# Folded evictions of the second group behind the first split of rows, and later items' weights behind the first gather

## The chip, the cores and the metric

The kernel is written for one Trainium2 chip and runs on one of its cores. The metric is device time in microseconds, the median of several runs. The engines are TensorE (PE; its weight loads have a row of their own, PEld), VectorE (DVE), ScalarE (ACT), GpSimd (POOL) and SyncE (SP). DMAs are issued by SP (queue q1), ACT (q10) and POOL (q0).

## The reference

A trunk of two layers over 1024 tokens of width 1024. Each layer is a token mixer and then a mixture of experts; every part has its own RMS norm and a residual add. Layer 0 mixes with a gated MLP, layer 1 with pooling; the pooling mixer ends in `y = concat(d @ w_group[g]) * scale` and `y @ w_out`. The mixture of experts is

```
g_idx = top 1 of softmax(x @ rg_w + rg_b)              # one of 4 groups
e_idx = top 2 of softmax(x @ re_w + re_b) in the group  # of its 8 experts
gate  = g_w * e_w / sum(e_w)
hid   = silu(xb @ w_gate[e]) * (xb @ w_up[e])           # xb: 128 rows of expert e
out[token] += gate * (hid @ w_down[e])
```

with 32 experts in each layer, inner width 512, all in float32.

## The kernel before

**Products.** Every float32 operand is split in two parts: `hi`, a copy that ACT makes in a rounded form, and `lo`, the rest, which DVE subtracts. PE forms hi·hi, hi·lo and lo·hi, three matmuls for each tile (`three`, lines 612 to 614).

**Items.** The tokens of an expert are dealt in blocks of 128 rows, the items. Item i needs 128 gathered rows (POOL, an indirect DMA from `normed`), their transposes (PE, `x_transposes`, line 842, into banks 4 and 5), the split of the transposed rows (`x_split`, ACT then DVE), eight weight units for gate and up (`gate_up`), SiLU (ACT), the product with up (DVE, `hidden`), its transposes (PE, `h_transposes`, line 878), four weight units for down (`down`) and a scatter of the weighted rows (POOL). A weight unit is 512 KB; SP loads it, ACT makes `w_hi` and DVE `w_lo` in a ring of four. The first three items are written out by hand, and the others run in a loop.

**Start of a mixture.** The router's last tiles, the ranks and the places run on PE and DVE. For items 0 and 1 the row numbers come from two small matmul sums (`first_slots`, then `first_tokens` on DVE, which counts `rt.first`). From item 2 on they come from lists in DRAM: POOL writes an entry of 16 bytes for each token and choice with 16 indirect DMAs (`list_tokens`, 8 for each half of the tokens), waits until all have landed (`rt.listed`), loads the lists' block for an item (`load_ahead`, line 541) and then issues its gather (line 534). POOL's order is: first half of the lists, gather 0, gather 1, second half, wait, `load_ahead`, ..., `gather(2)`. SP's order there is a list too: weights of items 1 and 2 stand in buffers that come free one by one, each behind its own semaphore.

**Folding.** In layer 0 alone, gaps of PE are filled with a product that layer 1's mixer uses, `w_group * scale @ w_out`, in four groups of four 128x512 tiles (`fold`). ACT evicts each tile (`fold_out`) into a staging buffer (`fold_stage`) and stores two tiles with one DMA to `folded` (`fold_store`, line 1101). `g.fold_out` counts evictions, `g.fold_stored` the stores that have landed (16 each). Groups 0 and 1 have the same two staging buffers, both in `bv`; `bv[:, 6144:7168]` is also SiLU's output and `bv[:, 7168:8192]` is the buffer for unit 4 of item 1. So ACT waits for the two stores of group 0 before it evicts group 1, and only then comes `x_split(0)`.

## Time and profile before

| | us |
|---|---|
| median of 3 runs | 2100.59 (2098.88 to 2103.7) |
| the profiled execution | 2105.99 |
| its span | 2104.3 |
| PE busy in the span | 2025.5 (96%) |
| DVE, ACT, POOL busy | 1568.2 (75%), 1363.9 (65%), 360.9 (17%) |

The profiled execution took 1.7 us more than its span. PE is busy for nearly all of it, so what can be won lies in the few stretches in which it waits. A timeline row gives the start in the span, the length, the engine, the line and the operation, how many were merged, and in brackets the idle time ahead of it with what ended it. `issue` there means that the profile shows no releaser. A matmul of 512 columns has a row of about 0.39 us at full clock, and a new one starts every 0.23 us.

### The profile page before, as it was taken

The page shows a single profiled execution, that of the slowest core. Times are in us where ns is not written, and L with a number is a line of the kernel's source. Part 1 is how long each engine was busy: PE and PEld are TensorE (multiplying, and loading weights), DVE is VectorE, ACT ScalarE, POOL GpSimd, SP SyncE. Part 2 cuts the span into 40 slices and gives each one's busy share as a digit, 9 for nine tenths or more (in the row PEclk, how much of TensorE's full clock was granted, in tenths as well). Part 3 has the DMA queues.
Part 4 walks back from the last instruction along what each step waited for, and adds up shares of the span by engine and source line. Part 5 has one row for each costly group of instructions (what it writes and reads, how often), then busy time and mean ns, then how long its engine had stood idle before and what let it go on. Part 6 is the DMA issues. An engine that isn't in the chain of part 4 may idle for free.

```text
span 2104.3 us, 32285 instructions
## 1 busy us (share of the span) xinstructions
PE 2025.5 (96%) x9566; PEld 1677.7 (80%) x9566; DVE 1568.2 (75%) x1878; ACT 1363.9 (65%) x1744; POOL 360.9 (17%) x439
## 2 busy tenths in 40 slices
PE   7999999999998999999999989998799999999996
PEld 6888778888876888888888868887588888888883
DVE  4334453335567999999999986767799999999995
ACT  3442244433446888888888874325588888888884
POOL 1000000000022222222222200001322222222220
PEclk9999999999989999999999999998799999999998
DMA  7332223333459999999999984233989999999996
GB/s 285 94 96 79 82 62 119 97 97 110 150 159 296 344 380 378 387 387 377 375 379 388 389 326 166 94 150 128 266 329 375 381 382 379 375 380 389 391 370 257
DMA packets 166952, 560.15 MB, mean 266 GB/s; under 512 B 31552, under 2 KB 32800, under 8 KB 164848
## 3 DMA queue, kind: packets, MB, share of 16 engines
q1 hardware_dynamic: 138960, 510.72, 65.2%
q0 software_dynamic: 25488, 39.57, 5.4%
q10 hardware_dynamic: 2448, 9.14, 1.1%
q8 instruction: 32, 0.52, 0.1%
q14 instruction: 24, 0.20, 0.0%
HBM read 541.94 MB, written 51.97 MB: 282 GB/s over the span
## 4 chain that ended last, share of the span: by engine, by line
PE 88%; DVE 5%; DMA 4%; ACT 1%; issue 1%; POOL 1%; SPq 0%; another core or an unknown queue 0%; POOLq 0%; ACTq 0%; DVEq 0%
PE bank L612 27%; PE bank L614 27%; PE bank L613 27%; PE bank L842 3%; PE bank L692 1%; PE bank L878 1%; DMA sbias<-y_rows 1%; DVE big L1410 1%; PE bank L681 1%; DVE big L1660 1%; DVE bank L1656 1%; DMA lists<-payload,place 1%; PE bank L731 1%; DMA folded<-big 1%; PE bank L626 0%
## 5 line engine op out<-in xcount | busy, mean ns | idle before, releaser
L612 PE MATMUL bank<-w_hi,a_hi 128*128 128x512 f32 x1944 | 773.4, 398 | 14.0 <-issue 11.0
L614 PE MATMUL bank<-w_hi,a_lo 128*128 128x512 f32 x1944 | 761.3, 392 | 0.0
L613 PE MATMUL bank<-w_lo,a_hi 128*128 128x512 f32 x1944 | 758.6, 390 | 0.0
L1402 DVE TENSOR_TENSOR w_lo<-raw,w_hi 128x1024 fp32r<-128x1024 f32 x372 | 454.7, 1225 | 348.8 <-ACT w_hi L1009 323.7
L1009 ACT ACTIVATE w_hi<-raw 128x1024 fp32r<-128x1024 f32 x372 | 392.8, 1060 | 452.7 <-PE bank L614 436.8
L1402 DVE TENSOR_TENSOR w_lo<-big,w_hi 128x1024 fp32r<-128x1024 f32 x530 | 620.8, 1220 | 30.9 <-ACT w_hi L1009 24.7
L1009 ACT ACTIVATE w_hi<-big 128x1024 fp32r<-128x1024 f32 x530 | 549.4, 1063 | 111.6 <-PE bank L614 92.4
L612 PEld LDWEIGHTS bank<-w_hi,a_hi 128*128 128x128 f32 x1944 | 367.3, 189 | 87.3 <-issue 14.6
L614 PEld LDWEIGHTS bank<-w_hi,a_lo 128*128 128x128 f32 x1944 | 366.2, 188 | 79.3
L613 PEld LDWEIGHTS bank<-w_lo,a_hi 128*128 128x128 f32 x1944 | 367.2, 189 | 73.1
L1402 DVE TENSOR_TENSOR a_lo<-bank,a_hi 128x512 fp32r<-128x512 f32 x227 | 147.6, 684 | 47.0 <-ACT a_hi L1009 40.3
L612 PE MATMUL bank<-a_hi,w_hi 128*128 128x512 f32 x384 | 149.6, 390 | 0.0
L614 PE MATMUL bank<-a_hi,w_lo 128*128 128x512 f32 x384 | 149.4, 389 | 0.0
L613 PE MATMUL bank<-a_lo,w_hi 128*128 128x512 f32 x384 | 149.4, 389 | 0.0
L1009 ACT ACTIVATE a_hi<-bank 128x512 fp32r<-128x512 f32 x227 | 125.2, 595 | 30.9 <-PE bank L842 18.6
L565 POOL DMA_INDIRECT y_rows<-big,metas x65 | 66.2, 1019 | 327.8 <-ACT big L1232 308.1
L612 PE MATMUL bank<-w_hi,y_hi 128*128 128x512 f32 x256 | 102.0, 398 | 4.9 <-DVE big L1660 2.6
L614 PE MATMUL bank<-w_hi,y_lo 128*128 128x512 f32 x256 | 100.6, 393 | 0.0
L613 PE MATMUL bank<-w_lo,y_hi 128*128 128x512 f32 x256 | 100.6, 393 | 0.0
L549 POOL COPY metas<-cols 128x4 int32<-128x4 int32 x61 | 65.5, 1074 | 153.9 <-PE bank L842 151.6
L558 POOL COPY metas<-cols 128x4 int32<-128x4 int32 x63 | 39.4, 625 | 295.1 <-DMA cols<-lists 295.1
L842 PEld LDWEIGHTS bank<-cf,big 128*128 128x128 f32 x520 | 72.6, 206 | 16.0 <-DMA big<-normed,metas 11.2
(199 smaller groups left out, 1746.8 us busy)
## 6 DMA issues: line engine op xcount, KB each, us to landing
big<-in_w_gate SPq DMA_DIRECT2D x260, 512.0 KB, 5.5
big<-in_w_up SPq DMA_DIRECT2D x254, 512.0 KB, 5.6
raw<-in_w_down SPq DMA_DIRECT2D x244, 512.0 KB, 5.5
raw<-in_a_w_in SPq DMA_DIRECT2D x64, 512.0 KB, 3.9
raw<-in_a_w_out SPq DMA_DIRECT2D x32, 512.0 KB, 3.3
big<-y_rows SPq DMA_DIRECT2D x12, 1024.0 KB, 7.4
big<-in_w_down SPq DMA_DIRECT2D x16, 512.0 KB, 11.4
raw<-in_b_w_in SPq DMA_DIRECT2D x16, 512.0 KB, 5.3
```

The lines of the kernel that those rows point to most:

```text
L549: nc.gpsimd.tensor_copy(meta_g, ahead_g).then_inc(M.meta_g, 1)
L558: nc.gpsimd.tensor_copy(meta_s, ahead_s).then_inc(M.meta_s, 1)
L565: pool.indirect_dma_start(out=y_rows[L][:, :], out_offset=bass.IndirectOffsetOnAxis(ap=meta[:, 1:2], axis=0), in_=rows.rearrange("p n f -> ...
L612: pe.matmul(dst, left_hi, right_hi, start=first, stop=False)
L613: pe.matmul(dst, left_hi, right_lo, start=False, stop=False)
L614: return pe.matmul(dst, left_lo, right_hi, start=False, stop=last)
L681: last = pe.transpose(bank[b + k // 4][:, k % 4 * P:(k % 4 + 1) * P], x_res[:, t, k * P:(k + 1) * P], ident)
L692: last = pe.matmul(bank[b][:, 0:LGC], xt[L][t][:, k * P:(k + 1) * P], router[:, k, :], start=k == 0, stop=k == KC - 1)
L731: last = pe.matmul(bank[c % nb][:, t * P:(t + 1) * P], v_all[:, t, c * P:(c + 1) * P], w_s[:, c * P * HEADS // SGU, :], start=True, stop=True)
L842: last = pe.transpose(bank[4 + k // 4][:, k % 4 * P:(k % 4 + 1) * P], rows[:, k // 2, k % 2, :], ident)
L1009: return nc.scalar.activation(dst, src, ACT.Copy)
L1402: return nc.vector.tensor_tensor(dst, src, f32(hi), ALU.subtract)
```

## The change

Six things are edited.

1. The staging buffers of group 1 are now `gain` and `raw[:, 2, :]`. ACT does `x_split(0)` first, then the four evictions of group 1, then waits for the two stores of group 0 and issues the two of group 1. SiLU waits for two stores instead of four. Unit 2 of item 0's down weights goes to `raw[:, 2, :]`, so SP loads it last, behind four stores. POOL's `load_gain` waits for four stores.
2. The fold tiles of group 1 take banks 3, 7, 1, 2 instead of 3, 1, 0, 2, and PE waits for the evictions in three steps (`evicted`) and for `rt.first` ahead of bank 7.
3. SP waits for gather 0 (`M.gathered`) before it loads units 5 to 7 of item 1 and all that follows; the loads of item 2 come in one run.
4. POOL calls `gather(2)` ahead of `scale_by(0)` and `load_gain`.
5. The transposed rows are handed over in halves: `M.x_full` counts twice per item, and `gate_up` waits for the second half at its third unit. `h_transposes(0)` moves from the second to the third unit of `gate_up(1)`.
6. On DVE, `unit(0)` and `list_places` of the second half move behind `first_tokens`.

SP in layer 0 from the stage where the lists are written, before (`big`, `spatial`, `vbias`, `raw` are buffers; gate and up are units of items 1 and 2, `raw<-in_w_down` of item 0):

```order
L341 DMA spatial<-in_w_up 128x1024 [waits moe0_raw5,route_first_full]
L341 DMA vbias<-in_w_up 128x1024 [waits moe0_raw6,route_weighted]
L341 DMA vbias<-in_w_up 128x1024 [waits moe0_raw7]
L345 DMA raw<-in_w_down 128x1024 x3
L341 DMA big<-in_w_gate 128x1024 [waits moe0_raw0,moe0_lo]
L345 DMA raw<-in_w_down 128x1024 [waits g_fold_lo]
L341 DMA big<-in_w_up 128x1024 [waits moe0_raw4,route_stored1,g_fold_stored]
L341 DMA big<-in_w_up 128x1024 [waits moe0_raw4,moe0_lo]
```

The same place of the changed kernel:

```order
L341 DMA spatial<-in_w_up 128x1024 [waits moe0_raw5,route_first_full,moe0_gathered]
L341 DMA vbias<-in_w_up 128x1024 [waits moe0_raw6,route_weighted]
L341 DMA vbias<-in_w_up 128x1024 [waits moe0_raw7]
L345 DMA raw<-in_w_down 128x1024 x2
L345 DMA raw<-in_w_down 128x1024 [waits g_fold_lo]
L341 DMA big<-in_w_up 128x1024 [waits moe0_raw4,route_stored1,g_fold_stored]
L341 DMA big<-in_w_gate 128x1024 [waits moe0_raw0,moe0_lo]
L341 DMA big<-in_w_up 128x1024 [waits moe0_raw4,moe0_lo]
L345 DMA raw<-in_w_down 128x1024 [waits g_fold_stored]
```

The first load waits for the gather, and one down unit has moved behind all eight loads of item 2 (of which one gate and one up unit are shown).

ACT in layer 0 around the second group's evictions, before (`big<-bank` is an eviction, `a_hi<-bank` the split of item 0's rows, `w_hi<-big` unit 4 of item 0):

```order
L1101 DMA folded<-big 128x1024 [waits g_fold_out]
L1009 ACTIVATE a_hi<-raw 128x1024 [waits g_fold_raw]
L1009 ACTIVATE big<-bank 128x512 [waits g_fold_full,g_fold_stored]
L1009 ACTIVATE big<-bank 128x512 [waits g_fold_full]
L1009 ACTIVATE big<-bank 128x512 [waits g_fold_full] x2
L1009 ACTIVATE a_hi<-bank 128x512 [waits moe0_x_full]
L1009 ACTIVATE w_hi<-big 128x1024 [waits moe0_used,moe0_raw4]
```

The same place of the changed kernel:

```order
L1117 DMA folded<-big 128x1024 [waits g_fold_out]
L1025 ACTIVATE a_hi<-raw 128x1024 [waits g_fold_raw]
L1025 ACTIVATE a_hi<-bank 128x512 [waits moe0_x_full] x2
L1025 ACTIVATE gain<-bank 128x512 [waits g_fold_full,g_hn]
L1025 ACTIVATE raw<-bank 128x512 [waits g_fold_full] x2
L1117 DMA folded<-gain 128x1024 [waits g_fold_out,g_fold_stored]
L1025 ACTIVATE w_hi<-big 128x1024 [waits moe0_used,moe0_raw4]
```

The wait for the stores has moved from ahead of the split of the rows to between that split and unit 4.

POOL from gather 1 to the loop, layer 1, before (`cols<-lists` is `load_ahead`, the two COPY rows take over the entries for scatter and gather):

```order
L523 DMA lists<-payload,place 32768x4 x7
L541 DMA cols<-lists 128x4 [waits route_listed]
L558 COPY metas<-cols 128x4 [waits moe1_ahead_s]
L481 DMA gain<-in_final_norm_g 128x1024 [waits moe1_meta_s,g_hn]
L549 COPY metas<-cols 128x4 [waits moe1_x_full,moe1_ahead_g]
L534 DMA big<-normed,metas 128x1024 [waits moe1_meta_g]
```

The same place of the changed kernel:

```order
L528 DMA lists<-payload,place 32768x4 x7
L546 DMA cols<-lists 128x4 [waits route_listed]
L554 COPY metas<-cols 128x4 [waits moe1_x_full,moe1_ahead_g]
L539 DMA big<-normed,metas 128x1024 [waits moe1_meta_g]
L563 COPY metas<-cols 128x4 [waits moe1_ahead_s]
L486 DMA gain<-in_final_norm_g 128x1024 [waits moe1_meta_s,g_hn]
```

The gather of item 2 stands two instructions earlier; the 512 KB of the gain now follow it in the same queue.

The diff:

```diff
@@ -220,9 +220,9 @@
         FOLD_LEFT_BANK = (6, 7, 0, 1)
         fold_raw = [[bv[:, 4096:5120], bv[:, 5120:6144]], [bv[:, 6144:7168], raw[:, 3, :]],
                     [vbias[:, 0:UNIT], vbias[:, UNIT:2 * UNIT]], [spatial[:, :], sbias[:, :]]]
-        fold_stage = [bv[:, 6144:7168], bv[:, 7168:8192]] * 2 + [bv[:, n * 1024:(n + 1) * 1024] for n in range(4)]
+        fold_stage = [bv[:, 6144:7168], bv[:, 7168:8192], gain[:, :], raw[:, 2, :]] + [bv[:, n * 1024:(n + 1) * 1024] for n in range(4)]
         FOLD_LEFT_AT, FOLD_RIGHT_AT = (0, 2, 11, 13), ((4, 5), (6, 7), (8, 9), (10, 15))
-        FOLD_BANKS = [[1, 0, 2, 4], [3, 1, 0, 2], [6, 7, 0, 1], [2, 3, 4, 5]]
+        FOLD_BANKS = [[1, 0, 2, 4], [3, 7, 1, 2], [6, 7, 0, 1], [2, 3, 4, 5]]
 
 
 
@@ -373,16 +373,21 @@
                 sp.wait_ge(rt.lg_full, TT * L + TT)
                 if L == 0:
                     fold_right(1, 1)
-                item_1(range(RING + 1 if L == 0 else RING, GU))
-                for j in range(DN - 1 if L == 0 else DN):
+                if L == 1:
+                    item_1(range(RING, RING + 1))
+                sp.wait_ge(M.gathered, 16)
+                item_1(range(RING + 1, GU))
+                for j in range(DN - 2 if L == 0 else DN):
                     load_dn(0, j)
-                item_2(range(RING))
                 if L == 0:
                     sp.wait_ge(g.fold_lo, 8)
                     load_dn(0, DN - 1)
+                    sp.wait_ge(g.fold_stored, 16 * 2)
+                    item_1(range(RING, RING + 1))
+                item_2(range(GU))
+                if L == 0:
                     sp.wait_ge(g.fold_stored, 16 * 4)
-                    item_1(range(RING, RING + 1))
-                item_2(range(RING, GU))
+                    load_dn(0, DN - 2)
                 for j in range(DN):
                     sp.wait_ge(M.lo, ROUND + j + 1)
                     sp.wait_ge(M.raw[GU + j], 16)
@@ -542,7 +547,7 @@
 
                 def gather(i):
 
-                    pool.wait_ge(M.x_full, i)
+                    pool.wait_ge(M.x_full, 2 * i)
                     waited()
                     pool.wait_ge(M.ahead_g, 16 * (i + 1 - FIRST))
                     waited()
@@ -584,11 +589,13 @@
                 gather_rows(1, xg1, rt.second)
                 list_tokens(1)
                 pool.wait_ge(rt.listed, 16 * 2 * TT * L + 16 * 2 * TT)
+                load_ahead(2, ahead_g, M.ahead_g)
                 load_ahead(0, ahead_s, M.ahead_s)
-                load_ahead(2, ahead_g, M.ahead_g)
+                gather(2)
                 scale_by(0)
+                if L == 0:
+                    pool.wait_ge(g.fold_stored, 16 * 4)
                 load_gain(2 * L + 2, A["norm_mix_g"][1] if L == 0 else A["final_norm_g"])
-                gather(2)
                 pool.wait_ge(rt.table, L + 1)
                 n = pool.value_load(table[0:1, 0, TABLE - 1:TABLE], min_val=E - 2, max_val=ITEMS_MAX - 2) + 2
                 load_ahead(3, ahead_g, M.ahead_g)
@@ -822,9 +829,10 @@
                     fold(0, 1, 0, (1,))
                     fold(0, 1, 1)
                     pe.wait_ge(g.fold_lo, 7)
+                    pe.wait_ge(g.fold_out, 3)
                     for n in range(4):
-                        if n:
-                            pe.wait_ge(g.fold_out, n)
+                        if n == 1:
+                            pe.wait_ge(rt.first, FIRST)
                         fold(1, n // 2, n % 2, (0,))
                     pe.wait_ge(g.fold_lo, 8)
                     for n in range(4):
@@ -840,12 +848,14 @@
                         rows = xg.rearrange("t (q p k) -> t q k p", p=P, k=2)
                     for k in range(KC):
                         last = pe.transpose(bank[4 + k // 4][:, k % 4 * P:(k % 4 + 1) * P], rows[:, k // 2, k % 2, :], ident)
-                    last.then_inc(M.x_full, 1)
+                        if k % 4 == 3:
+                            last.then_inc(M.x_full, 1)
 
                 def gate_up(i, lo_wait, gap, left_hi=x_hi, left_lo=x_lo, ahead_of=()):
 
-                    pe.wait_ge(M.x_lo, 2 * (i + 1))
                     for j in range(GU):
+                        if j in (0, 2):
+                            pe.wait_ge(M.x_lo, 2 * i + (1 if j == 0 else 2))
                         for at, work in ahead_of:
                             if at == j:
                                 work()
@@ -894,12 +904,18 @@
                                          start=True, stop=True)
                     last.then_inc(rt.row_full, 1)
 
+                def evicted(count):
+
+                    if L == 0:
+                        pe.wait_ge(g.fold_out, count)
+
                 x_transposes(0)
-                if L == 0:
-                    pe.wait_ge(g.fold_out, 8)
-                gate_up(0, lambda j: pe.wait_ge(M.lo, j + 1), DN, ahead_of=((DN, lambda: x_transposes(1)), (DN, table_rows)))
+                evicted(4)
+                gate_up(0, lambda j: pe.wait_ge(M.lo, j + 1), DN,
+                        ahead_of=((DN, lambda: evicted(7)), (DN, lambda: x_transposes(1)), (DN, table_rows)))
                 pe.wait_ge(M.silu, 1)
-                gate_up(1, lambda j: pe.wait_ge(M.lo, ROUND + j + 1), 0, x1_hi, x1_lo, ((1, lambda: h_transposes(0)),))
+                gate_up(1, lambda j: pe.wait_ge(M.lo, ROUND + j + 1), 0, x1_hi, x1_lo, ((2, lambda: h_transposes(0)),))
+                evicted(8)
                 x_transposes(2)
                 down(0, lambda j: pe.wait_ge(M.lo, ROUND + GU + j + 1))
                 h_transposes(1)
@@ -1212,15 +1228,15 @@
                     copy(w_hi[:, c % RING, :], slots[c]).then_inc(M.hi, 1 + gap)
 
                 def x_split(i, dst=x_hi):
-                    act.wait_ge(M.x_full, i + 1)
                     for b in range(2):
+                        act.wait_ge(M.x_full, 2 * i + b + 1)
                         copy(dst[:, 4 * b:4 * b + 4, :].rearrange("p k t -> p (k t)"), bank[4 + b][:, :]) \
                             .then_inc(M.x_hi, 1)
 
                 def silu(i):
                     act.wait_ge(M.used, ROUND * i + DN)
                     if L == 0 and isinstance(i, int) and i == 0:
-                        act.wait_ge(g.fold_stored, 16 * 4)
+                        act.wait_ge(g.fold_stored, 16 * 2)
                     nc.scalar.activation(silu_g, bank[0][:, :], ACT.Silu).then_inc(M.silu, 1)
 
                 def h_split(i, dst=h_hi):
@@ -1266,12 +1282,14 @@
                                     fold_store(i // 2, i // 2 + 1)
                             act.wait_ge(g.fold_raw, 16 * 8)
                             fold_right_hi(1, 1)
-                            act.wait_ge(g.fold_stored, 16 * 2)
+                        x_split(0)
+                        if L == 0:
+                            act.wait_ge(g.hn, HT * (n1 + 1))
                             for i in range(4):
                                 fold_out(1, i)
-                                if i % 2:
-                                    fold_store(2 + i // 2, 3 + i // 2)
-                        x_split(0)
+                            act.wait_ge(g.fold_stored, 16 * 2)
+                            for i in (2, 3):
+                                fold_store(i, i + 1)
                     unit(c, 1, c - 3 if c >= RING else None, DN if c == GU - 1 else 0)
                 x_split(1, x1_hi)
                 silu(0)
@@ -1722,13 +1740,13 @@
                 choose_group(L, 1)
                 choose_experts(L, 1)
                 mark_chosen(L, 1)
-                unit(0, 1).then_inc(M.lo, 1)
                 places(L, 1)
                 ranked_slots(L, 1)
-                list_places(L, 1)
                 for i in range(FIRST):
                     first_tokens(L, i)
+                list_places(L, 1)
                 weights(L, 1)
+                unit(0, 1).then_inc(M.lo, 1)
                 if L == 0:
                     fold_right_lo(1, 1)
                 for c in range(1, RING):
```

## Rows read from the trace of the kernel before

**Rows 1.** Timeline of ACT in layer 0: start, length, operation, idle time ahead.

```profile
627.57 0.33 ACTq L1101 DMA_DIRECT2D folded<-big  x1
...
638.29 1.08 ACT L1009 ACTIVATE big<-bank 128x512 f32<-128x512 f32 x2 [9.29 <-DMA folded<-big]
...
641.27 1.08 ACT L1009 ACTIVATE a_hi<-bank 128x512 fp32r<-128x512 f32 x2 [0.40 <-ACT big L1009]
...
669.22 1.06 ACT L1009 ACTIVATE w_hi<-raw 128x1024 fp32r<-128x1024 f32 x1 [0.30 <-DMA big<-in_w_down]
```

**Rows 2.** Timeline of PE in layer 0.

```profile
633.18 1.11 PE L842 MATMUL bank<-cf,big 128*128 128x128 f32 x8
643.29 0.77 PE L612 MATMUL bank<-w_hi,a_hi 128*128 128x512 f32 x1 [9.00 <-issue]
...
660.26 0.66 PE L878 MATMUL bank<-cf,big 128*128 128x128 f32 x4 [1.04 <-DVE big L1774]
...
670.33 1.11 PE L842 MATMUL bank<-cf,big 128*128 128x128 f32 x8
```

**Rows 3.** Timeline of PE in layer 1.

```profile
1484.70 1.98 PE L842 MATMUL bank<-cf,big 128*128 128x128 f32 x8 [9.07 <-DMA big<-normed,metas]
1488.69 0.80 PE L612 MATMUL bank<-w_hi,a_hi 128*128 128x512 f32 x1 [2.01 <-issue]
...
1506.17 0.65 PE L878 MATMUL bank<-cf,big 128*128 128x128 f32 x4 [1.04 <-DVE big L1774]
...
1518.02 1.22 PE L842 MATMUL bank<-cf,big 128*128 128x128 f32 x8 [1.65 <-DMA big<-normed,metas]
```

**Rows 4.** Timeline of POOL in layer 1.

```profile
1476.89 1.05 POOL L534 DMA_INDIRECT big<-normed,metas  x1 [2.26 <-DVE metas L1454]
...
1501.83 1.17 POOL L541 DMA_DIRECT2D cols<-lists  x2 [11.37 <-DMA lists<-payload,place]
1507.17 0.19 POOL L558 COPY metas<-cols 128x4 int32<-128x4 int32 x1 [4.17 <-DMA cols<-lists]
...
1508.48 1.22 POOL L549 COPY metas<-cols 128x4 int32<-128x4 int32 x1
1510.58 1.17 POOL L534 DMA_INDIRECT big<-normed,metas  x1 [0.87 <-POOL metas L549]
```

**Rows 5.** Timeline of DVE in layer 0, the split of item 0's rows.

```profile
641.90 1.29 DVE L1402 TENSOR_TENSOR a_lo<-bank,a_hi 128x512 fp32r<-128x512 f32 x2 [8.23 <-ACT a_hi L1009]
```

**Rows 6.** Windows: length, busy us of PE, PEld, DVE, ACT, POOL, PE clock, DMA, GB/s.

```profile
643.30:647.30 4.00, 4.00 (x10) 3.13 (x11) 3.39 (x15) 1.01 (x1) 0.00 (x0) 0.50 0.87 209
...
659.30:670.40 11.10, 10.14 (x47) 8.46 (x48) 10.27 (x14) 8.19 (x9) 0.57 (x1) 1.00 0.98 383
```

**Rows 7.** Timeline of POOL in layer 0.

```profile
624.17 1.06 POOL L534 DMA_INDIRECT big<-normed,metas  x1 [5.83 <-DVE metas L1454]
...
647.90 1.17 POOL L541 DMA_DIRECT2D cols<-lists  x2 [9.46 <-DMA lists<-payload,place]
652.98 0.63 POOL L558 COPY metas<-cols 128x4 int32<-128x4 int32 x1 [3.92 <-DMA cols<-lists]
...
655.82 1.07 POOL L534 DMA_INDIRECT big<-normed,metas  x1 [0.88 <-POOL metas L549]
```

**Rows 8.** Timeline of POOL in the loop of layer 0, one gather.

```profile
691.63 1.05 POOL L534 DMA_INDIRECT big<-normed,metas  x1 [0.87 <-POOL metas L549]
```

**Rows 9.** DMA queues, 691 to 696 us: packets, MB, share of 16 engines.

```profile
q0 software_dynamic: 176, 0.31, 24.1%
```

**Rows 10.** DMA queues, 636 to 647 us.

```profile
q1 hardware_dynamic: 553, 2.01, 92.9%
```

**Rows 11.** DMA queues, 660 to 670 us, all queues together.

```profile
DMA packets 1184, 3.95 MB, mean 395 GB/s; under 512 B 223, under 2 KB 223, under 8 KB 1182
```

**Rows 12.** Timeline of DVE in layer 1, unit 0 of item 0.

```profile
1471.31 1.22 DVE L1402 TENSOR_TENSOR w_lo<-big,w_hi 128x1024 fp32r<-128x1024 f32 x1
```

**Rows 13.** DMA queues, 1488 to 1500 us.

```profile
q1 hardware_dynamic: 524, 1.91, 101.8%
```

## The prediction

> **What bounds the kernel now.** I read the page first: PE is busy for 96% of the span, so a change pays only where PE stands still. The chain of waits, gone through in order of time, has two such places near the edits: the start of each mixture of experts.
>
> In layer 0 the timeline of ACT shows the cause [rows 1]. The store issued at 627.57 has to land before the next eviction may write its buffer; that is at 638.29, after 9.29 us of idle time. Four evictions follow, and only at 641.27 comes the split of item 0's rows. PE had finished the transposes of these rows at 634.3 and then stood still for 9.00 us, to 643.29 [rows 2]. It came to those transposes without a wait, so the gather was there in time.
>
> In layer 1, which has no folding, PE waits 9.07 us for gather 0, 2.01 us for the split, 1.04 us for the hidden product and 1.65 us for gather 2 [rows 3]. POOL shows what stands ahead of gather 2: the wait of 11.37 us for the lists' writes, the load of their entries, the copy for the scatter at 1507.17, the load of the gain, and the gather's own copy at 1508.48 [rows 4].
>
> **Staging buffers, and the split ahead of the evictions (layer 0).** After four of eight transposes, half of 1.11 us, the first half of the rows is there at 633.7 [rows 2]. I allow 0.1 us to ACT; DVE starts 0.63 us after ACT (641.27 to 641.90) and takes half of 1.29 us, and PE follows 0.10 us later [rows 1, 2, 5]. So PE starts at 633.7 + 0.1 + 0.63 + 0.65 + 0.1 = 635.2 instead of 643.29: 8.1 us. In the 4 us after 643.3 PE ran at a granted clock of 0.50 (1.2 GHz), and ten matmuls took 3.98 us. At full clock 42 of them fill the 9.6 us from the end of the four transposes at 660.26 to 670.33, 0.23 us each, so ten need 2.3 us. The stretch from 659.3 to 670.4 holds an idle time of 1.04 us and keeps 1.00 [rows 2, 6]. The idle time left here is about 1 us, so I count the other 1.7 us as well; at the other end it is nothing.
>
> The wait for the stores doesn't vanish, it now stands ahead of unit 4 of item 0 on ACT, and behind it are all later units. ACT is done with the four evictions (2.2 us) near 637.2. PE needs unit 4 after four units of six matmuls and the transposes of item 1: 635.2 + 24 x 0.23 + 1.1 = 641.8. If the store lands at 638.2 as before, two issues of 0.33 us, a split of 1.06 us on ACT and 1.2 us on DVE end near 641.3. Cost 0; each microsecond that it lands after 638.7 costs one, at worst until the lists have landed at 647.9, 9 us [rows 1, 7]. I take 0, as gather 0 and the store now have the queues to themselves until SP starts.
>
> **`h_transposes(0)` one unit later (both layers).** The 1.04 us ahead of it [rows 2, 3] go; the split of the hidden rows then comes nearer to unit 4, which may cost the same again. I take 0.5 us, bounds 0 and 1.0. PE is thus ready for the transposes of item 2 at 670.33 - 8.1 - 1.7 - 0.5 = 660.0, 10.3 us earlier.
>
> **Gather 2 in layer 0.** Its copy may start at 652.98 when nothing else stands ahead, 1.8 us earlier than before, so the gather is issued at 654.0 instead of 655.82 [rows 7]. The slowest one here needs 7.4 us to PE's start (1510.58 to 1518.02), one in the loop, issued at 691.63, had moved all its packets by 696, 4.4 us [rows 3, 4, 8, 9]. It lands between 654.0 + 7.4 = 661.4 and, if the lists land 2 us earlier, 656.4. PE waits 0 to 1.4 us; I take 0, since the middle is 658.9.
>
> **SP's hold (layer 0).** Before, SP issued the weights of items 1 and 2 as their buffers came free. Now it waits for gather 0, issued at 624.17 [rows 7], which I put at 629.5 (see layer 1 for the 5.5 us), so bytes flow from 631. The last of the 16 loads that matter is now unit 2 of item 0's down weights: 16 x 0.524 = 8.4 MB. While the lists were written, q1 moved 2.01 MB in 11 us, 0.18 MB/us [rows 10]; later all queues moved 0.395 MB/us [rows 11]. If the slow stretch ends at 644 (its issue ends at 638.4 as before, but the writes can start some 4 us earlier, behind the gathers), 13 us x 0.18 = 2.4 MB are in by then; 6.0 MB, two stores (1.05 MB), the gain and gather 2 (0.76 MB) remain: 7.8 / 0.395 = 19.8 us, 664 us. PE needs that unit after the transposes (0.9 us) and two units of down (12 x 0.23): 663.7, and ACT's split of 1.06 us and DVE's of 1.22 us stand ahead [rows 1, 12], so it has to land by 661.4. PE loses 664 - 661.4, 3 us with rounding up. Bounds: 0 (slow stretch over at 638) and 8 (over at 652). The other loads have 7 us or more to spare by the same sum. The Trainium skill, "DMA: Bandwidth & Descriptors", section "Issuing engines are not separate DMA queues", says that DMAs from SP, ACT and GpSimd share the same 16 engines and interleave. By that rule the hold makes no bandwidth: what the gather gains, the weights pay later, which is the sign of the 3 us above.
>
> Layer 0: 10.3 - 3.0 = 7.3 us.
>
> **Layer 1.** `unit(0)` takes 1.22 us [rows 12] and leaves the path from the second half's choice to the row numbers (`list_places` does too, which I leave out). The ranks on PE hide part of it: bounds 0 and 1.2, taken 0.6; in layer 0, where PE comes late to the transposes, 0. Gather 0 landed 7.8 us after its issue at 1476.89, beside weights; with SP held back I take 5.5 us (4.4 in the loop plus 1 for landing): 1476.3 + 5.5 = 1481.8, 2.9 us earlier, bounds 0.6 and 4.0 [rows 3, 4, 8, 9]. The split in halves starts after half of 1.98 us: 1.0 + 0.1 + 0.63 + 0.65 + 0.1 = 2.5 us instead of 3.99, 1.5 us. With 0.5 us of `h_transposes` PE is ready for item 2 at 1518.02 - 1.65 - 4.9 = 1511.5.
>
> Gather 2 sets the end. From 1501.83 its copy comes at 1507.17 instead of 1508.48 (1.3 us), the 0.52 MB of the gain no longer go ahead in its queue (1.3 us at 0.395 MB/us), and the whole chain starts 0.6 us earlier: 1514.8 [rows 4, 11]. The lists may land earlier too, as their writes start sooner: between 0 and 8 us, taken 2: 1512.8. Layer 1 gains 5.2 us, bounds 1.9 (lists as before, gain's bytes no help) and 6.5 (PE's own path).
>
> The loop gets a second wait and register work per item on PE and ACT, once for each item. PE has its next matmul in 0.23 us across all such waits of before, so I count 0.
>
> **Sum.** 7.3 + 5.2 = 12.5 us. The profiled execution took 2105.99 us, 5.4 us above the median of 2100.59; the change should give 2093.5 under the profiler's execution and 2100.6 - 12.5 = 2088 as a median. With the bounds of SP's hold and of layer 1, 4 to 17 us, its own range is 2084 to 2096.
>
> **Rivals.**
>
> The hold does not do what it says (the gather is slow for another reason, as its own descriptors or the lists ahead of it). For: in layer 0 the gather was in time beside weights. Then layer 1 gains only 3.2 us by POOL's order, and in layer 0 the store lands as late as the lists allow, say 7 us of the 10.3 lost: 6.5 us, 2094.
>
> The lists land later. All 16 loads now run beside the second half's writes, where before some were done. If that puts `rt.listed` 6 us later in both layers, gather 2 ends at 667.4 (gain 2.9 us) and 1520.8 (loss 2.8 us): no change, 2100.5. Against: q1 moved 2.01 MB in that stretch before [rows 10], so the writes had company then too.
>
> Slower: the weights starve PE. The place is unit 2 of item 0's down weights, last in SP's order and shut in behind eight other loads. In layer 1, 1488 to 1500, q1 moved 1.91 MB in 12 us, 0.16 MB/us [rows 13]. If that rate holds from 631 until the unit is there, it lands at 631 + 8.4 / 0.16 = 683.5, 22 us after PE needs it; less 10.3 and layer 1's 5.2 the kernel is 6.6 us slower, 2107. It decides from a mean rate below 0.183 MB/us (8.4 MB in the 46 us to 676.9). Against: the slow rate lasted only as long as the lists were written. The same page of the Trainium skill, section "Specifications", has DMA engines do a read-modify-write for transfers below 512 B; the lists' entries have 16 B, and rows 10 beside rows 11 agree that they are dear. By that rule, the more weights stand beside them, the worse.
>
> **How the numbers follow.** Forecast 62%, the idle hold 18%, late lists 12%, starved weights 8%. A measurement here tells no change from one of 0.2%, about 4 us. The first two are faster: 80%; the third is the same: 12%; the last is slower: 8%. For the range I take the forecast's 2084 to 2096, 3 us more below for parts of layer 0 that I set to nothing or halved, and 2 above towards the late lists: 2081 to 2098.
>
> **What would show it.** PE's idle time after the first transposes in layer 0 near 1 us, and its clock at 1.00 behind it; ACT's eviction into `gain` behind the split; SP's first held load 1 to 2 us after gather 0; in layer 1 gather 0 landing within 6 us and PE waiting about 1 us for gather 2. The forecast is wrong if ACT stands for several microseconds ahead of unit 4, if PE waits for a unit of item 0's down weights for more than 8 us, or if `rt.listed` comes later than 10 us (layer 0) or 12 us (layer 1) after the last issue.

## The result, and the profile after

The changed kernel takes 2096.28 us (median of 16 runs, 2092.7 to 2099.15); the kernel before, timed in the same rounds, 2101.75 (2098.88 to 2106.0). The ratio is 0.9974, with a 95% interval of 0.9968 to 0.9981: 5.5 us faster, between 4.0 and 6.7. The forecast was 2088, with a gain of 12.5. Of its two terms, layer 0 gained about what was forecast, and layer 1 gained nothing.

The profiled execution of before lies 4.2 us above its median, that of after (2096.32) on it. A second trace of the kernel before (run e5 below, 2102.62) is near its median too, so after is compared with that one where the two traces of before differ.

The page of the changed kernel: busy time, share of the span, instructions.

```profile
span 2094.7 us, 32415 instructions
PE 2023.5 (97%) x9566; PEld 1677.0 (80%) x9566; DVE 1567.1 (75%) x1878; ACT 1362.9 (65%) x1744; POOL 358.0 (17%) x439
```

PE in layer 0 of the changed kernel, which answers to [rows 2] (start, length, operation, idle time ahead):

```profile
628.05 1.11 PE L850 MATMUL bank<-cf,big 128*128 128x128 f32 x8
630.14 0.47 PE L619 MATMUL bank<-w_hi,a_hi 128*128 128x512 f32 x1 [0.98 <-issue]
...
645.23 0.60 PE L888 MATMUL bank<-cf,big 128*128 128x128 f32 x4
...
658.40 1.77 PE L850 MATMUL bank<-cf,big 128*128 128x128 f32 x8 [3.92 <-DMA big<-normed,metas]
```

ACT at the same place, which answers to [rows 1], and its wait for the last down unit of item 0:

```profile
628.72 1.08 ACT L1025 ACTIVATE a_hi<-bank 128x512 fp32r<-128x512 f32 x2 [4.84 <-PE bank L850]
629.69 1.09 ACT L1025 ACTIVATE gain<-bank 128x512 f32<-128x512 f32 x2
...
632.24 1.06 ACT L1025 ACTIVATE w_hi<-big 128x1024 fp32r<-128x1024 f32 x1 [0.48 <-PE bank L621]
...
660.94 2.01 ACT L1025 ACTIVATE w_hi<-raw 128x1024 fp32r<-128x1024 f32 x2 [8.02 <-DMA raw<-in_w_down]
```

The 9.00 us of PE are 0.98, the 1.04 us ahead of the hidden product are gone, and ACT reaches unit 4 without waiting for a store. New is a wait of 3.92 us for gather 2.

PE in layer 1, which answers to [rows 3]:

```profile
1470.76 1.98 PE L850 MATMUL bank<-cf,big 128*128 128x128 f32 x8 [4.85 <-DMA big<-normed,metas]
1473.30 0.79 PE L619 MATMUL bank<-w_hi,a_hi 128*128 128x512 f32 x1 [0.56 <-DVE a_lo L1420]
...
1490.53 0.60 PE L888 MATMUL bank<-cf,big 128*128 128x128 f32 x4
...
1506.79 1.98 PE L850 MATMUL bank<-cf,big 128*128 128x128 f32 x8 [7.03 <-DMA big<-normed,metas]
```

POOL in layer 1, which answers to [rows 4]; the first row below is gather 0, the second the last list, then the entries' load, its copy, and gather 2:

```profile
1466.59 1.05 POOL L539 DMA_INDIRECT big<-normed,metas  x1 [3.89 <-DVE metas L1472]
...
1480.32 1.38 POOL L528 DMA_INDIRECT lists<-payload,place  x1 [0.30 <-issue]
1491.28 1.17 POOL L546 DMA_DIRECT2D cols<-lists  x2 [9.59 <-DMA lists<-payload,place]
1497.86 0.69 POOL L554 COPY metas<-cols 128x4 int32<-128x4 int32 x1 [5.41 <-DMA cols<-lists]
1499.43 1.15 POOL L539 DMA_INDIRECT big<-normed,metas  x1 [0.87 <-POOL metas L554]
```

PE loses less ahead of item 0 (4.85 instead of 9.07 us of waiting, 0.56 instead of 2.01) and then waits 7.03 us for gather 2, where it waited 1.65. The transposes behind that wait take 1.98 us instead of 1.22.

To compare layers across kernels, one stretch is measured in every trace: from POOL's issue of the first list of the first half to PE's transposes of item 3, the first in the loop. All edits lie inside it, but for the halves of edit 5, which the loop repeats for each item. "Landing" is the time from the issue of the last list to the issue of the entries' load, which waits for the lists.

| kernel | stretch, layers 0 / 1, us | landing, 0 / 1 | PE waits for gather 2, 0 / 1 | ratio to before, 95% interval |
|---|---|---|---|---|
| before, first trace | 80.2 / 72.6 | 10.4 / 12.3 | 0 / 1.65 | |
| before, second trace (e5) | 79.0 / 71.7 | 11.7 / 11.1 | 0 / 1.51 | |
| changed kernel | 70.8 / 74.8 | 10.6 / 11.0 | 3.92 / 7.03 | 0.9974 (0.9968 to 0.9981) |
| e1, hold in layer 0 only | 72.3 / 72.4 | 10.5 / 11.8 | 4.60 / 2.56 | 0.9966 (0.9954 to 0.9979) |
| e2, hold in layer 1 only | 73.1 / 71.9 | 11.8 / 8.9 | 6.39 / 3.74 | 0.9978 (0.9969 to 0.9987) |
| e3, layer 1 waits for the lists | 69.6 / 65.0 | 9.4 / 5.0 | 2.43 / 0 | 0.9939 (0.9927 to 0.9952) |
| e4, staging only | 71.9 / 74.5 | 11.3 / 10.1 | 1.47 / 2.97 | 0.9991 (0.9981 to 1.0002) |
| e6, POOL's old order | 73.4 / 75.6 | 10.4 / 10.4 | 6.62 / 8.20 | 0.9992 (0.9983 to 1.0001) |
| e7, both layers wait for the lists | 65.9 / 65.1 | 6.4 / 4.2 | 0.41 / 0 | 0.9899 (0.9884 to 0.9914) |
| e8, filler ahead of item 2 | 72.3 / 69.9 | 10.6 / 10.3 | 4.67 / 0.65 | 0.9962 (0.9949 to 0.9976) |
| e9, before with that wait | 73.6 / 72.1 | 8.2 / 5.0 | 0 / 0 | 0.9966 (0.9954 to 0.9977) |
| e10, e7 without the hold | 67.1 / 66.7 | 7.3 / 5.0 | 0.64 / 0 | 0.9927 (0.9914 to 0.9939) |
| e11, only item 2 waits | 73.3 / 72.6 | 11.1 / 10.5 | 3.50 / 5.84 | 0.9968 (0.9956 to 0.9979) |
| e12, e7 with a filler | 66.4 / 65.8 | 7.2 / 6.4 | 2.19 / 0 | 0.9907 (0.9893 to 0.9921) |

The same code gives 69.6 to 73.3 us in layer 0 (changed kernel, e1, e3, e8, e11) and 71.9 to 74.8 in layer 1 (changed kernel, e2), so a single trace is good to some 2 us there. The loss of 3 us that the changed kernel's trace has in layer 1 is therefore no firm figure: e2, with the same code there, has 71.9, as much as the kernel before. What both traces show is that the 5.2 us forecast for this layer did not come.

### The profile page after: what moved, and what is told of

Read it like the earlier page. It is cut to its first block, busy times and chain, and to the rows that moved or that the text cites. A ratio compares the mean times of both kernels' runs of the same rounds, so it can differ in the third digit from the quotient of the medians.

```text
span 2094.7 us, 32415 instructions
## 1 busy us (share of the span) xinstructions
PE 2023.5 (97%) x9566; PEld 1677.0 (80%) x9566; DVE 1567.1 (75%) x1878; ACT 1362.9 (65%) x1744; POOL 358.0 (17%) x439
## 4 chain that ended last, share of the span: by engine, by line
PE 87%; DVE 5%; DMA 5%; ACT 1%; issue 1%; POOL 1%; SPq 0%; POOLq 0%; DVEq 0%; ACTq 0%
PE bank L619 27%; PE bank L621 26%; PE bank L620 26%; PE bank L850 3%; PE bank L699 1%; PE bank L888 1%; DVE big L1428 1%; DMA big<-in_w_up 1%; PE bank L688 1%; DVE big L1678 1%; DVE bank L1674 1%; DMA raw<-in_w_down 1%; DMA big<-normed,metas 1%; PE bank L738 1%; DMA big<-y_rows 1%
## 5 line engine op out<-in xcount | busy, mean ns | idle before, releaser
L620 PEld LDWEIGHTS bank<-w_lo,a_hi 128*128 128x128 f32 x1944 | 366.9, 189 | 72.6
L554 POOL COPY metas<-cols 128x4 int32<-128x4 int32 x61 | 65.4, 1072 | 159.7 <-PE bank L850 135.6
L850 PEld LDWEIGHTS bank<-cf,big 128*128 128x128 f32 x520 | 73.4, 206 | 21.4 <-DMA big<-normed,metas 12.4
L850 PE MATMUL bank<-cf,big 128*128 128x128 f32 x520 | 74.4, 287 | 15.8 <-DMA big<-normed,metas 15.8
```

Source lines behind the costliest of these rows:

```text
L554: nc.gpsimd.tensor_copy(meta_g, ahead_g).then_inc(M.meta_g, 1)
L620: pe.matmul(dst, left_hi, right_lo, start=False, stop=False)
L850: last = pe.transpose(bank[4 + k // 4][:, k % 4 * P:(k % 4 + 1) * P], rows[:, k // 2, k % 2, :], ident)
```

## The experiments

In the expectations theory A is that the lists' way to gather 2, slowed by the weights beside it, sets the start of the loop. Its rivals are given with each.

**e1 and e2: the hold in one layer alone.**

```diff
-                sp.wait_ge(M.gathered, 16)
+                if L == 0:        # e2: if L == 1
+                    sp.wait_ge(M.gathered, 16)
```

> The changed kernel with SP's new wait for gather 0 in layer 0 only. Theory A, the hold moves 16 weight loads onto the writing of the lists and the load of their entries, so gather 2 of layer 1 comes no earlier and PE stands cold: without it gather 0 of layer 1 lands 3 us later again (PE waits some 8 us for it instead of 4.85), but the lists land within 10 us of the last issue, the entries within 5.2 us instead of 6.42, PE waits 3 us or less for gather 2 instead of 7.03 and keeps its clock; the loop of layer 1 starts 1 to 4 us earlier, about 2094. Theory B, lists, entries and gather take their own time whatever SP does: PE starts item 2 within 1 us of where the changed kernel does and only waits less, since it is ready later; 2095.5 to 2097. Layer 0 is that of the changed kernel and shows how far it varies between executions.

> The changed kernel with SP's new wait for gather 0 in layer 1 only. Theory A: in layer 0 the loads start some 5 us earlier, fewer of them run beside the lists, gather 2 comes 1 to 3 us earlier than 658.40 against the mixer and its wait of 3.92 us shrinks; about 2094. Theory B: gather 2 as before; gather 0 is 1 to 3 us later beside the weights, but PE has that to spare, as it waits for gather 2 anyway; 2096, within 1 us of the changed kernel. Theory C, the hold is what brought the gain in layer 0 (stores and gather 0 with the queues to themselves): ACT waits for the stores ahead of unit 4 and PE with it, 4 to 7 us of the gain go, 2100 to 2103. Layer 1 is that of the changed kernel: PE waits about 7 us for gather 2 again and falls to 0.50 if that is no accident of one execution.

e1 took 2092.48 us, e2 2094.96. PE and POOL in layer 1 of e1, without the hold: the first four transposes of item 0, the transposes of item 2, and the entries' load.

```profile
1474.09 1.13 PE L851 MATMUL bank<-cf,big 128*128 128x128 f32 x4 [7.34 <-DMA big<-normed,metas]
1506.13 1.98 PE L851 MATMUL bank<-cf,big 128*128 128x128 f32 x8 [2.56 <-DMA big<-normed,metas]
```

```profile
1492.46 1.16 POOL L547 DMA_DIRECT2D cols<-lists  x2 [10.81 <-DMA lists<-payload,place]
```

Gather 0 is 2.5 us slower without the hold (7.34 us of waiting against 4.85), as forecast, but the lists land no earlier: 11.8 us after the last issue against 11.0, and 8.9 in e2, which has the hold there. So theory A falls in the form that the hold itself shifts weights onto the lists. Its wait of 3 us or less for gather 2 came, but the clock fell all the same, and its time can't be told from theory B's: the ratio 0.9966 is 2094.6 us in the rounds of the result, with an interval that holds both. SP issues the first of its loads at 1466.54 in e1 and at 1470.73 in the changed kernel, but in both eleven of them are out by 1478, 5.8 MB, and q1 moves only 4.15 MB in the 19 us to 1485 in e1. So weights are still in the queues when the last list is issued (1480.7 and 1480.32). In layer 0 removing the hold changes nothing that the spread of a trace would not cover (73.1 against 69.6 to 73.3), so theory C falls too. Neither ratio can be told from that of the changed kernel.

**e3: SP waits in layer 1 until the lists have landed.** Twelve of the 16 loads stand behind that wait, units 4 to 7 of item 1 ahead of it.

```diff
                 item_1(range(RING + 1, GU))
+                if L == 1:
+                    sp.wait_ge(rt.listed, 16 * 2 * TT * L + 16 * 2 * TT)
                 for j in range(DN - 2 if L == 0 else DN):
```

> The changed kernel, and in layer 1 SP also waits until the lists have landed before it loads the down weights of item 0 and the weights of item 2 (12 of the 16 loads). Theory A: the lists land 8 to 9 us after the last issue instead of 10.67, the entries in 5 us instead of 6.42, gather 2 in 6 instead of 7.31, so PE starts item 2 some 4 us earlier and at full clock, the loop 4 to 6 us earlier; 2091, if the down weights still come in time (they flow from 1488 and are needed from 1500; 0.4 MB/us makes 4.8 MB, nine loads). Theory B: the lists land as late as now, gather 2 too, and the weights come late on top: 2097 to 2101.

2085.91 us, a larger gain than theory A had put. POOL in layer 1 of e3, from the last list to gather 2, then PE's hidden product and the transposes of item 2:

```profile
1477.66 1.67 POOL L530 DMA_INDIRECT lists<-payload,place  x1 [0.30 <-issue]
1482.69 1.16 POOL L548 DMA_DIRECT2D cols<-lists  x2 [3.36 <-DMA lists<-payload,place]
1487.26 0.36 POOL L556 COPY metas<-cols 128x4 int32<-128x4 int32 x1 [3.40 <-DMA cols<-lists]
1488.49 1.74 POOL L541 DMA_INDIRECT big<-normed,metas  x1 [0.87 <-POOL metas L556]
```

```profile
1488.39 0.60 PE L890 MATMUL bank<-cf,big 128*128 128x128 f32 x4
1497.47 1.11 PE L852 MATMUL bank<-cf,big 128*128 128x128 f32 x8
```

Landing takes 5.03 us instead of 10.96, the entries 4.57 instead of 6.58, and PE comes to item 2 without a wait and at full clock. The weights, issued from 1482.42, were in time. The DMA queues around the last list's issue show what differs, in e3 (1476 to 1482 us; packets, MB, share of 16 engines) and in the changed kernel (1480 to 1486):

```profile
q0 software_dynamic: 102, 0.01, 1.8%
q1 hardware_dynamic: 1, 0.00, 0.0%
```

```profile
q1 hardware_dynamic: 160, 0.59, 95.0%
q0 software_dynamic: 39, 0.00, 1.0%
```

The lists (q0) alone need 1.8% of the engines. Beside weights (q1) only 39 of their packets pass in as long a time.

**e4: the staging buffers and the split alone.** SP without the hold, POOL and DVE in the order of before.

```diff
-                sp.wait_ge(M.gathered, 16)
...
+                item_2(range(RING))
...
-                item_2(range(GU))
+                item_2(range(RING, GU))
...
-                gather(2)
                 scale_by(0)
...
+                gather(2)
...
+                unit(0, 1).then_inc(M.lo, 1)
                 places(L, 1)
                 ranked_slots(L, 1)
+                list_places(L, 1)
                 for i in range(FIRST):
                     first_tokens(L, i)
-                list_places(L, 1)
                 weights(L, 1)
-                unit(0, 1).then_inc(M.lo, 1)
```

> The changed kernel without SP's hold, with POOL's and DVE's order of the kernel before; what is left is the staging buffers of the late evictions, the split ahead of them, the split in halves, the hidden rows' transposes one unit later, and SP's order of loads as the buffers need it. Theory A: nearly all of the measured gain of 5.5 us is here, in layer 0: 2095 to 2097, layer 1 within 1.5 us of the kernel before. Theory C, the hold and POOL's order carry half of it or more: 2098.5 to 2101. In layer 0 gather 2 stands behind the scatter's copy and the gain's load again: PE waits for it 1.5 to 3 us longer than 3.92, if the lists land as in the changed kernel.

2097.74 us. Layer 0 has 71.9 us, so nearly the whole gain of that layer comes with this part. The total gain is smaller than theory A's: in layer 1 of this trace PE is ready earlier by the halves, waits 2.97 us for gather 2 and falls to the low clock, and the stretch is as long as in the changed kernel. The ratio lies 0.0017 above that of the changed kernel, about as much as e6 below finds for POOL's order alone. In layer 0 PE waits 4.05 us for unit 4 of item 1, which SP loads behind four units of item 2 here:

```profile
651.23 0.50 PE L617 MATMUL bank<-w_hi,a_hi 128*128 128x512 f32 x1 [4.05 <-DVE w_lo L1418]
```

**e5: the kernel before once more.**

> The kernel before once more, for a second trace. In the first, gather 0 of layer 0 was issued 16.25 us after the first list of the first half, in the five later kernels 12.2 to 14.3, and its time was 5.7 us above the median of 23 runs. Theory A, the stretch ahead of gather 0 in layer 0 was slow in that one execution: here it takes 12 to 14 us, from that first list to the transposes of item 3 pass 75 to 78 us instead of 80.22, and the time is 2098 to 2102. Theory B, this stretch is always so long before the change: 80 us again, and the gain of some 9 us in layer 0 has to be lost elsewhere. Layer 1: PE waits 1 to 3 us for gather 2.

Theory B: 78.96 us in layer 0 and a time at the median. The first trace was not unlucky there by more than 1.3 us, and gather 0 comes late (16.3 and 15.4 us behind the first list) in both traces of before and in none with the new code (12.2 to 14.4). POOL's issue of gather 0 is not late in e9 either (14.4), which has the old code with most of SP's loads held. POOL and PE in layer 1 of e5: the entries' load, its first copy, gather 2, the first transposes of item 2.

```profile
1499.12 1.17 POOL L541 DMA_DIRECT2D cols<-lists  x2 [10.11 <-DMA lists<-payload,place]
1504.48 0.19 POOL L558 COPY metas<-cols 128x4 int32<-128x4 int32 x1 [4.18 <-DMA cols<-lists]
...
1507.05 1.16 POOL L534 DMA_INDIRECT big<-normed,metas  x1 [0.87 <-POOL metas L549]
```

```profile
1514.37 0.87 PE L842 MATMUL bank<-cf,big 128*128 128x128 f32 x5 [1.51 <-DMA big<-normed,metas]
```

**e6: POOL's old order.**

```diff
+                load_ahead(0, ahead_s, M.ahead_s)
                 load_ahead(2, ahead_g, M.ahead_g)
-                load_ahead(0, ahead_s, M.ahead_s)
-                gather(2)
                 scale_by(0)
...
                 load_gain(2 * L + 2, A["norm_mix_g"][1] if L == 0 else A["final_norm_g"])
+                gather(2)
```

> The changed kernel with POOL's order of before in both layers: entries of the scatter first, its copy and the load of the gain ahead of gather 2. Theory A, gather 2 sets the start of the loop in both layers, and POOL's order is worth what it was put at, 1 to 2.5 us a layer: gather 2 is issued 2.5 to 3 us behind the entries' landing instead of 1.6, PE waits that much longer, 2098 to 2100. Theory B, the order is worth nothing, since the gather moves at the speed that the weights leave it: 2095.5 to 2097.

2101.24 us; the ratio is 0.0018 above that of the changed kernel, 3.8 us. Theory A: the order is worth about 2 us a layer, if the two share it alike. POOL in layer 1 of e6:

```profile
1500.41 0.89 POOL L563 COPY metas<-cols 128x4 int32<-128x4 int32 x1 [5.02 <-DMA cols<-lists]
1501.89 0.54 POOL L486 DMA_DIRECT2D gain<-in_final_norm_g  x1 [0.59 <-POOL metas L563]
1504.44 1.20 POOL L539 DMA_INDIRECT big<-normed,metas  x1 [0.87 <-POOL metas L554]
```

From the entries to the gather's issue pass 4.03 us, 1.57 in the changed kernel. The gather itself takes 7.4 us with the gain's bytes ahead of it and 7.4 without.

**e7: SP waits for the lists in both layers.** e3, and in layer 0 this order:

```diff
                 item_1(range(RING + 1, GU))
+                if L == 0:
+                    sp.wait_ge(g.fold_stored, 16 * 2)
+                    item_1(range(RING, RING + 1))
+                sp.wait_ge(rt.listed, 16 * 2 * TT * L + 16 * 2 * TT)
                 for j in range(DN - 2 if L == 0 else DN):
                     load_dn(0, j)
                 if L == 0:
+                    sp.wait_ge(g.fold_stored, 16 * 4)
+                    load_dn(0, DN - 2)
                     sp.wait_ge(g.fold_lo, 8)
                     load_dn(0, DN - 1)
-                    sp.wait_ge(g.fold_stored, 16 * 2)
-                    item_1(range(RING, RING + 1))
                 item_2(range(GU))
-                if L == 0:
-                    sp.wait_ge(g.fold_stored, 16 * 4)
-                    load_dn(0, DN - 2)
```

> The kernel of the run e3, and SP waits for the lists in layer 0 too before it loads the down weights of item 0 and all of item 2; there unit 4 of item 1 comes ahead of that wait, and unit 2 of the down weights ahead of item 2's. Theory A, the lists of layer 0 are slowed by the weights as in layer 1: they land 5 to 7 us after the last issue instead of 9 to 10, gather 2 is there when PE comes to it (no wait of 2.4 to 6.4 us as in the four kernels with it), the loop of layer 0 starts 3 to 5 us earlier, 2081 to 2083. Theory B, in layer 0 the four stores of the folds and the loads of item 1 are enough to slow them, or the down weights come late: 2085 to 2088.

2081.57 us, as theory A had it: 1.01% below the kernel before (0.86 to 1.16%), the best of the study. PE at the transposes of item 2 in layers 0 and 1:

```profile
654.75 1.20 PE L851 MATMUL bank<-cf,big 128*128 128x128 f32 x8 [0.41 <-DMA big<-normed,metas]
...
1493.85 1.11 PE L851 MATMUL bank<-cf,big 128*128 128x128 f32 x8
```

**e8: PE kept busy during the wait for gather 2 in layer 1.**

```diff
                 evicted(8)
+                if L == 1:
+                    for k in range(24):
+                        pe.matmul(bank[4][:, :], x1_hi[:, 0, :], x1_hi[:, 0:4, :].rearrange("p k t -> p (k t)"), start=True, stop=True)
                 x_transposes(2)
```

> The changed kernel, and in layer 1 PE does 24 matmuls of 128x512 whose result nobody reads (into a bank that the transposes of item 2 write over) between the second product of item 1 and the transposes of item 2. Theory A, the fall of the granted clock to 0.50 behind the long wait for gather 2 costs some 2 us on its own: the transposes of item 2 take 1.1 us instead of 1.98 and the first matmuls 0.23 instead of 0.43, the time from gather 2 to the transposes of item 3 is 18 us instead of 20.3, 2094 to 2095. Theory B, the clock falls whatever stands there, or its cost is caught up before item 3: 2096 to 2097.

2095.75 us; the interval overlaps that of the changed kernel, so the verdict rests on the trace. Windows from the start of the transposes of item 2, 5.2 us long (length, busy us of PE, PEld, DVE, ACT, POOL, PE's granted clock, DMA share, GB/s), first in the changed kernel, then in e8:

```profile
1506.80:1512.00 5.20, 5.20 (x17) 4.43 (x18) 1.38 (x2) 1.77 (x3) 1.22 (x2) 0.50 0.78 294
```

```profile
1505.00:1510.20 5.20, 5.17 (x26) 4.45 (x27) 2.51 (x3) 3.21 (x4) 1.23 (x2) 1.00 0.90 346
```

Behind the wait of 7.03 us PE runs at 0.50 (1.2 GHz) and does 17 instructions; behind 24 matmuls that nobody reads it keeps 1.00 (2.4 GHz) and does 26. From these transposes to those of item 3 pass 20.28 and 17.91 us, so the fall costs 2.4 us, as theory A had it.

**e9: the wait for the lists in the kernel before.** In layer 0 unit 4 of item 1 goes ahead of the wait, behind the four stores.

```diff
                 item_1(range(RING + 1 if L == 0 else RING, GU))
+                if L == 0:
+                    sp.wait_ge(g.fold_stored, 16 * 4)
+                    item_1(range(RING, RING + 1))
+                sp.wait_ge(rt.listed, 16 * 2 * TT * L + 16 * 2 * TT)
...
-                item_2(range(RING))
...
-                    sp.wait_ge(g.fold_stored, 16 * 4)
-                    item_1(range(RING, RING + 1))
-                item_2(range(RING, GU))
+                item_2(range(GU))
```

> The kernel before with nothing of the change, and only SP's wait for the lists in both layers, ahead of the down weights of item 0 and the weights of item 2 (in layer 0 unit 4 of item 1 comes ahead of it). Theory A, the lists are slowed by the weights beside them, but before the change PE itself was late: the lists land 4 to 6 us after the last issue in both layers, PE's wait of 1.5 us for gather 2 in layer 1 goes, the stores of layer 0 land some us earlier, and that is all: 2095 to 2099. So the change and this wait are worth more together (2081.6) than the sum of each alone. Theory B, the wait for the lists is worth its 15 us whatever kernel it stands in: 2086 to 2089.

2096.45 us, 7.2 below the kernel before in its rounds: theory A. ACT waits 6.32 us for the store in layer 0, where it waited 9.29 [rows 1]:

```profile
631.56 1.08 ACT L1010 ACTIVATE big<-bank 128x512 f32<-128x512 f32 x2 [6.32 <-DMA folded<-big]
```

Layer 1 gains nothing (72.1 us): there PE itself was late, and the lists that land 5.0 us after the last issue find nobody waiting. The change alone gives 5.5 us, the wait alone 7.2, both together (e7) 20.6.

**e10: e7 without the change's hold.**

```diff
-                sp.wait_ge(M.gathered, 16)
```

> The kernel of the run e7 without the change's wait of SP for gather 0 in either layer; the wait for the lists stays. Theory A, with the lists out of the way gather 0 of layer 1 sets PE's path, so that hold is worth there what it was put at: gather 0 lands 2 to 3.5 us later, 2083.5 to 2085. Theory B, three or four loads of item 1 beside gather 0 do it no harm, 16 did: within 1 us of 2081.6.

2087.63 us, 0.9927 against 0.9899, and the intervals just meet. Gather 0 of layer 1 takes 3.0 us longer to PE (7.32 for 4.29), as theory A had it and as the hold was put at, and PE waits 8.0 us for it instead of 4.96. So theory A in kind: once gather 2 is in time, the hold pays, which it could not in e1. The size is open: the two ratios lie 6 us apart, theory A had 2 to 3.5, and the stretches of the two traces show 1.1 us in layer 0 and 1.6 in layer 1.

**e11: only item 2's weights wait.**

```diff
                 for j in range(DN - 2 if L == 0 else DN):
                     load_dn(0, j)
...
+                if L == 1:
+                    sp.wait_ge(rt.listed, 16 * 2 * TT * L + 16 * 2 * TT)
                 item_2(range(GU))
```

> The changed kernel, and in layer 1 SP waits for the lists only ahead of item 2's weights: 8 of 16 loads may run beside them, where the changed kernel lets all and the run e3 four. If the lists' writes lose by the bytes that stand beside them, they land between the 11 us behind the last issue of the changed kernel and the 5.0 us of e3: 7 to 9 us, PE waits 1 to 4 us for gather 2, 2088 to 2092. If the first four loads already did the harm that is left, or the item 2 loads all of it: 2085.5 to 2087.

2096.61 us and a landing of 10.5 us: none of the cases expected. The landing does not follow the bytes in all. What differs between the two traces is whether loads still move when the last list is issued: the four loads of e3 are done by 1476 but for one packet, before that issue (1477.66); with eight, q1 was still moving behind it. That this alone decides was not tried.

**e12: a filler ahead of item 0 in e7.** Twelve matmuls as in e8 ahead of `x_transposes(0)` in layer 1.

> The kernel of the run e7, and in layer 1 PE does 12 matmuls of 128x512 that nobody reads ahead of the transposes of item 0, in place of the wait of 4.96 us. If the half clock behind that wait (transposes 1.98 us, first matmuls 0.79) is what makes the stretch from the transposes of item 0 to those of item 1 take 10.6 us instead of 7.7 as in layer 0, it shrinks by 1.5 to 3 us, now that nothing waits behind it: 2079 to 2080. If the clock stays low since 12 matmuls are not enough, or gather 0 was late by as much: 2081.6 or 1 us more.

2084.06 us, no better than e7. PE is busy for 4.72 us of the wait, and most of the transposes still run at the low clock:

```profile
1459.67 4.72 PE L915 MATMUL bank<-a_hi 128*128 128x512 f32 x12
1466.38 1.76 PE L851 MATMUL bank<-cf,big 128*128 128x128 f32 x8 [1.99 <-DMA big<-normed,metas]
```

The stretch from the transposes of item 0 to those of item 1 takes 10.2 us instead of 10.6. The filler did raise the clock: it was granted 0.50 from 1460 to 1463 and 1.00 from 1464 to 1466.4. But gather 0 took 1.6 us longer here than in e7 (5.87 us for 4.29), PE stood still for 1.99 us behind the filler, and from 1467 to 1473 the clock was 0.50 again. A filler that lasts until the gather lands was not tried.

## Why the prediction was wrong

**Layer 0 came out, by a different road.** The split ahead of the evictions: PE starts 2.09 us after its first transposes instead of 10.11 [rows 2], 8.0 us for the 8.1 forecast. The clock at 1.00 behind it: `gate_up(0)` takes 5.57 us to the transposes of item 1 instead of 7.61, 2.0 for 1.7. ACT's wait for the stores ahead of unit 4 cost nothing, as said. The down unit that SP loads last, for which 3.0 us were taken off, landed at 660.9; ACT waited 8.02 us for it, but PE did not, since it stood still for gather 2 until 658.40. Without that it would have waited: PE was ready for item 2 at 654.5 and by the prediction's 0.9 us + 12 x 0.23 needed the unit near 658.1, and DVE had it split near 663.2. The 5 us between them are an estimate from these rows. Two things were missed. Gather 0 and the transposes of item 0 come 3 to 5 us earlier in the stretch (20.4 us behind the first list, 23.3 and 25.3 before), which the forecast had put at 0. It is not DVE's order, since e4 has it without that (20.0 us). Nor does it need the staging part: e9, the old code with most of SP's loads held, has 21.6 us. What brings it stays open. And gather 2, which lands at 658.40, inside the forecast's 656.4 to 661.4, therefore finds PE waiting 3.92 us instead of 0 to 1.4, and cold: 2.2 us more to item 3 than the 17.8 of before. Against e5 the layer gained 2.9 (gather 0) + 7.8 (split) + 2.8 (`gate_up(0)`) - 3.1 (up to item 2) - 2.2 (clock) = 8.2 us, where 8.1 + 1.7 + 0.5 - 3.0 = 7.3 were forecast. The split and the clock behind it came out for the stated reason; that the total fits is in part luck, as a gain that was put at 0 made up for losses at gather 2.

One of the prediction's signs of being wrong was met, the lists of layer 0 landing later than 10 us after the last issue (10.6). The kernel before has 10.4 and 11.7 there, so that sign could not tell the cases apart.

**Layer 1 is where the forecast failed.** PE's own path up to item 2 came out. Gather 0 takes 4.2 us from its issue to PE instead of 6.3 in e5 (and 7.8 in the first trace), the split 2.54 instead of 3.99, the 1.04 us are gone, and PE is ready for item 2 4.7 us earlier than in e5; 4.9 was forecast. The step that failed is "gather 2 sets the end", which should have come 5.2 us earlier (1512.8 instead of 1518.02). In the changed kernel's trace it came 0.8 us later in its stretch. Its terms, each against e5:

- the copy moved ahead, forecast 1.3: gained 1.0;
- the gain's bytes out of the queue, forecast 1.3: gained 0 (7.36 us for 7.32; e6 shows the same);
- the chain started earlier, forecast 0.6: lost 0.6 up to the last list's issue. Gather 0 was issued 0.5 us earlier, but POOL's issues of gather 1 and of the last list but one take 1.75 and 1.42 us instead of some 1.0;
- the lists land earlier, forecast 2: gained 0.1;
- the entries' load, not in the sum: lost 1.2 (6.58 us for 5.36).

That gives 1.0 - 0.6 + 0.1 - 1.2, some 0.7 of the 0.8 us. PE, ready 4.7 us earlier, waits 5.5 us longer, and the fall of its clock costs 2.35 us (20.28 for 17.93), which no term of the sum had. Together 3.1 us lost where 5.2 gained were forecast.

e2 has the same code in this layer, and there the lists landed 2.2 us earlier than in e5 and gather 2 came 2.4 us earlier; PE waited 3.74 us, and the fall of its clock (20.59 us to item 3) took 2.7 us back. So how late the lists land differs from one execution to the next, between 0.8 us lost and 2.4 gained in this term, and in both traces it stays far below 5.2. The price of the clock is in both. The lower bound of the layer, 1.9, took the lists "as before" and missed that a longer wait is not free.

The chain of waits of the changed kernel in layer 1 says it in five rows (start, length, what):

```profile
1480.32 10.67 DMA lists<-payload,place
...
1491.28 6.42 DMA cols<-lists
1497.86 0.70 POOL metas L554
...
1499.43 7.31 DMA big<-normed,metas
1506.79 1.98 PE bank L850 x8
```

24.4 us of DMA stand on the path, and in this trace none of the three is shorter than in e5 by more than 0.1 us. e3 made them shorter: 5.0, 4.6 and then a gather that nobody waits for.

**The sum.** Layer 0 +8.2, layer 1 -3.1, and 1.1 us at the end of the kernel, where a wait of DVE for the last rows, 1.01 us in e5, is missing in the changed kernel; why is open. That is 6.2 of the 6.3 us between the spans of e5 (2101.0) and of the changed kernel (2094.7).

**The rivals.** "The hold does nothing" is near the truth for the time (e1, e2), but not for its reason: the hold does make gather 0 faster, and PE then waits for gather 2 instead. "The lists land later" named the right place and the wrong cause: they land about as late as before, and it is PE that comes earlier. No weights starved PE. In the changed kernel the loads run beside the lists as soon as gather 0 is in, and in e3 the lists land 6 us earlier once nothing else is on the engines. The Trainium skill, "DMA: Bandwidth & Descriptors", section "Issuing engines are not separate DMA queues", says that DMAs of all issuing engines interleave on the same 16 engines. Both traces agree with that. The prediction drew from it that a hold only moves time; e7 shows that it gives some where the held loads have slack.

## What to carry to other kernels

Before a wait is shortened, follow every input of the next step back to its first DMA: PE's own path and the chain lists, entries, gather ran side by side here, and what was gained on the first came back as a wait on the second, plus a lower clock. A bulk prefetch should be held back until the small, latency-bound transfers on the path have landed, not only until the first of them has, and then checked against the time at which its data are needed. Two edits on parallel paths have to be tried together: here 5.5 and 7.2 us alone made 20.6.
